# Down matrices: the low weight part of a plain slot in one VectorE operation

### What is the reference?

```python
# block 1
h = rmsnorm(x, norm_mlp_pre[l])
f = jnp.square(jax.nn.relu(h @ w_ff1[l])) @ w_ff2[l]
x = x + rmsnorm(f, norm_mlp_post[l])
...
# block 2
m = rmsnorm_2(h, norm_mlp[l]) @ w_up[l]
h = h + jnp.square(jax.nn.relu(m)) @ w_down[l]
```

### What was edited?

The two subtractions of 1024 columns, each behind its own half of the rounding, become one of 2048 columns behind both halves, which counts `split_ready` up by two.

```diff
                     V.tensor_tensor(x_low, pair_of(r), x_high.bitcast(f32), ALU.subtract).then_inc(chunk_ready, 1)
-                    for half_ in range(2):
-                        w = slice(SLOT // 2 * half_, SLOT // 2 * (half_ + 1))
-                        dve.wait_ge(rounded, 2 * (SPLIT0[name] + PAIRS * h + r) + half_ + 1)
-                        V.tensor_tensor(split_slot(wl_t, k)[:, w], ring_slot(n)[:, w], split_slot(wh_t, k)[:, w].bitcast(f32),
-                                        ALU.subtract).then_inc(split_ready, 1)
+                    dve.wait_ge(rounded, 2 * (SPLIT0[name] + PAIRS * h + r) + 2)
+                    V.tensor_tensor(split_slot(wl_t, k), ring_slot(n), split_slot(wh_t, k).bitcast(f32),
+                                    ALU.subtract).then_inc(split_ready, 2)
```

### Where does the old version spend its time?

How to read it: one execution, slowest core, us unless ns; L and a number is a source line. 1 busy time by engine, 2 the same in 40 slices (tenths; PEclk the granted TensorE clock), 3 DMA queues, 4 the chain that set the end, 5 groups by cost and what they waited for, 6 DMA issues and landing times.

```text
span 2220.9 us, 32913 instructions
## 1 busy us (share of the span) xinstructions
PE 2198.2 (99%) x13144; PEld 1895.6 (85%) x13144; DVE 1612.1 (73%) x2012; ACT 1162.6 (52%) x1687; POOL 93.2 (4%) x66
## 2 busy tenths in 40 slices
PE   8999999999999999999999999999999999999998
PEld 8888988888888888888898988888888888888887
DVE  6878565665454599899886578847454547998997
ACT  6433465543443466566664466646434345665664
POOL 0553000000000000000000000000000000000000
PEclk9999999999999999999999999999999999999999
DMA  8364445565556566668654533455556555666663
GB/s 328 120 154 160 152 134 212 166 190 189 189 188 189 186 194 207 195 205 262 197 162 144 171 115 98 138 196 163 185 189 189 189 189 174 216 198 198 210 199 113
DMA packets 169923, 402.65 MB, mean 181 GB/s; under 512 B 15296, under 2 KB 30912, under 8 KB 165968
## 3 DMA queue, kind: packets, MB, share of 16 engines
q1 hardware_dynamic: 158496, 394.83, 55.3%
q10 hardware_dynamic: 11312, 6.22, 1.2%
HBM read 398.90 MB, written 2.13 MB: 181 GB/s over the span
## 4 chain that ended last, share of the span: by engine, by line
PE 96%; DVE 2%; ACT 1%; issue 0%; DMA 0%; ACTq 0%; DVEq 0%
PE ps L768 21%; PE ps L773 11%; PE ps L840 7%; PE ps L841 7%; PE ps L842 7%; PE ps L657 5%; PE ps L665 3%; PE ps L854 3%; PE ps L855 3%; PE ps L856 3%; PE ps L666 3%; PE ps L667 3%; PE ps L1069 2%; PE ps L1071 2%; PE ps L1070 2%; PE ps L679 2%
## 5 line engine op out<-in xcount | busy, mean ns | idle before, releaser
L2484 DVE TENSOR_TENSOR w_low<-raw_weights,w_high 128x1024 fp32r<-128x1024 f32 (+1 forms) x403 | 474.2, 1215 | 421.4 <-ACT w_high L1572 418.1
L1572 ACT ACTIVATE w_high<-raw_weights 128x1024 fp32r<-128x1024 f32 (+1 forms) x378 | 377.3, 1046 | 408.3 <-PE ps L773 280.2
L768 PE MATMUL ps<-x_split,w_high 128*128 128x512 f32 x2048 | 494.1, 391 | 1.7 <-DVE x_split L2472 1.7
L768 PEld LDWEIGHTS ps<-x_split,w_high 128*128 128x128 f32 x2048 | 374.6, 188 | 74.2 <-issue 3.0
L773 PEld LDWEIGHTS ps<-x_split,w_low 128*128 128x128 f32 x2048 | 265.8, 191 | 12.1
L773 PE MATMUL ps<-x_split,w_low 128*128 128x256 f32 x2048 | 269.4, 283 | 0.0
L840 PE MATMUL ps<-w_high,x_split 128*128 128x512 f32 x672 | 261.9, 390 | 0.1
L841 PE MATMUL ps<-w_low,x_split 128*128 128x512 f32 x672 | 261.5, 389 | 0.0
L842 PE MATMUL ps<-w_high,x_split 128*128 128x512 f32 x672 | 261.4, 389 | 0.0
L2569 DVE TENSOR_TENSOR w_low<-raw_weights,w_high 128x1024 fp32r<-128x1024 f32 x168 | 197.8, 1219 | 1.1 <-ACT w_high L1673 1.0
L1673 ACT ACTIVATE w_high<-raw_weights 128x1024 fp32r<-128x1024 f32 x168 | 167.6, 1046 | 0.0
(11 more groups left out here) (378 smaller groups left out, 3664.8 us busy)
## 6 DMA issues: line engine op xcount, KB each, us to landing
raw_weights<-in_w_ff SPq DMA_DIRECT2D x128, 1024.0 KB, 5.4
raw_weights<-in_w_up SPq DMA_DIRECT2D x64, 1024.0 KB, 5.2
raw_weights<-in_w_down SPq DMA_DIRECT2D x64, 1024.0 KB, 5.5
raw_weights<-in_w_in SPq DMA_DIRECT2D x62, 1024.0 KB, 5.5
raw_weights<-in_w_out SPq DMA_DIRECT2D x32, 1024.0 KB, 4.9
raw_weights<-in_w_mem_kv SPq DMA_DIRECT2D x7, 1024.0 KB, 14.7
residual<-in_xT SPq DMA_DIRECT2D x2, 2048.0 KB, 13.6
region<-t_table ACTq DMA_DIRECT2D x1, 3072.0 KB, 18.9
```

Of the source, the lines that this page charges most:

```text
L768: nc.tensor.matmul(hidden_ps(g)[:, c], w[:, P * c:P * c + P], xs[:, kt], start=(kt == 0), stop=False, skip_group_check=True)
L1572: nc.scalar.activation(split_slot(wh_t, k)[:, r], ring_slot(n)[:, r], ACT.Copy).then_inc(rounded, 1)
L2484: V.tensor_tensor(split_slot(wl_t, k)[:, r], ring_slot(n)[:, r], split_slot(wh_t, k)[:, r].bitcast(f32), ALU.subtract).then_inc(split_read ...
```

### How fast was the old version?

| | |
|---|---|
| median of three runs | 2222.5 us (2222.1 to 2223.85) |
| the profiled execution's own time | 2222.66 us |
| its span in the profile | 2220.9 us |
| TensorE matmul busy | 2198.2 us (99%) |
| TensorE weight load busy | 1895.6 us (85%) |
| VectorE busy | 1612.1 us (73%) |
| ScalarE busy | 1162.6 us (52%) |
| mean granted clock of TensorE | 0.999 |
| DMA, mean over the span | 181 GB/s |

### What did the forecast say?

TensorE was taken to bound the kernel, VectorE's saving moving no end; two starts at 0.6 us and a few tenths at the ends of passes were summed to +1.0 us, giving 2223.5 us, range 2221.0 to 2226.5 us.

### Faster or slower?

Change in run time: +0.12%.

The changed kernel takes 2225.42 us (median of 22 runs, 2224.85 to 2226.73) against 2222.7 us (22 runs, 2222.1 to 2224.31): +2.72 us, a ratio of 1.0012 with a 95% interval of 1.0007 to 1.0018. It is slower, by less than 0.2%. The profiled execution of the changed kernel has a span of 2224.0 us, 3.1 us more than before.

What follows compares the result with a forecast made beforehand.

Steps and rivals of the forecast that it cites:

- the first half of the mechanism: Plain slots of the down matrices: VectorE, which used to start while ScalarE rounded the second half, starts later, adding latency.
- VectorE's saved time would move no end: 84 plain slots: TensorE does not wait for VectorE, so nearly all the saved time becomes idle time.
- The amount, 12.5 us: VectorE time saved over 84 plain slots: 149 ns each, two operations of 1219 ns becoming one of 2289 ns.
- the second slot of each down matrix would start about 0.6 us later: Second slot, first down matrix: one operation from 789.7 would end at 792.0, so the slot starts about 0.6 us later.
- two starts at 0.6 us: Term of the sum: two slot starts, each 0.6 us later, counted towards the total of +1.0 us.
- a few tenths at the ends of passes: Ends of passes: a few tenths of a us of delay, counted towards the total of +1.0 us.
- the last but one slot of the last pass: VectorE would begin about 1 us later than 2192.86 and end near 2196.2, about when TensorE comes.
- The strongest way to a slower kernel: Some 37 of 84 plain slots: the later end stalls TensorE 0.6 us each, about 22 us, giving 2245 us.
- as the forecast said of most of them: Plain slots other than the tight ones: most are rounded well ahead.

### Why was the prediction right, and where a term was too small?

The forecast was no change by 0.2%, a little slower: 2223.5 us, with 2221.0 to 2226.5 us as the range. Measured were 2225.42 us, +2.72 us where the forecast had +1.0 us. The direction and the first half of the mechanism held, a later start that TensorE has to wait for. The larger half of the loss came by a way that the forecast did not have, a delay carried through VectorE's row of work to a later slot; that the time still lay within the range is owed to the width of the range.

The main cause is the later start. VectorE used to begin a slot's low part while ScalarE was still rounding the second half; in the change it waits for both. At two slots of each down matrix TensorE has no slack for that and stands still longer: the second slot of the matrix and the first slot of its second pass. TensorE's idle times in the two matrices, six in all, grew from 2.14 to 4.78 us, and the two matrices from 669.72 to 672.54 us together. The wide operation is not the cause: with two narrow operations that both wait for the whole rounding the kernel took 2226.35 us. With the two half waits put back at three slots of each matrix (the second, and the last two of the first pass), and 78 of the 84 operations left wide, the matrices took 669.40 us, 0.3 us less than before the change, and the kernel 2223.03 us.

Point by point:

- That VectorE's saved time would move no end was right: 6.4 us of busy time went (1612.1 to 1605.7 us), and the end did not come earlier. The amount, 12.5 us, was wrong by a factor of two. It came from 149 ns a slot, two operations of 1219 ns less one of 2289 ns, but two consecutive operations overlap: the pair occupies 2.35 to 2.36 us in the timeline, the wide one 2.29 us, so 0.07 us is saved a slot. The Trainium skill has this in "Vector Engine (DVE) Microarchitecture Reference", section 5.2: about 75 ns per instruction after queue overlap; this trace's 0.07 us agrees.
- That the second slot of each down matrix would start about 0.6 us later was right: its idle time grew by 0.69 us in both. 0.24 and 0.22 us came back at slot 6, where VectorE was late before at the end of a row of its own work, and its shorter operations help.
- The sum did not hold by its own terms: two starts at 0.6 us and a few tenths at the ends of passes are 1.2 us and those tenths, not 1.0 us.
- "A few tenths at the ends of passes" is the term that was mis-sized. Slot 0 of the second pass lost 0.83 us in the first matrix and 0.89 us in the second, 1.72 us in all, more than half of the loss. The forecast had looked at the last but one slot of the last pass, where the wait grew as foretold (0.26 to 1.27 us) but TensorE's loads show no idle time behind it. The same slot of the first pass was not read: behind it VectorE has the combination, the last slot and the sums for the next pass in one unbroken row, so a delay is carried some 12 us on to the first slot of the second pass, which was already 0.45 us late in the first matrix and 0.32 us in the second.
- Two waits stand in that row, in the last but one slot and in the last slot of the first pass, and either alone is enough. With the half waits put back at the first of them only (and at the second slot of the matrix), the idle time at the first slot of the second pass, 1.28 us in the changed kernel's first matrix, stayed at 1.11 us, with the other only at 1.12 us; with both it fell to 0.45 us, the value of before. The second did not show in the changed kernel's trace, since the first delay covered it.
- The strongest way to a slower kernel, a stall of 0.6 us in some 37 slots and 2245 us, did not come: TensorE waits longer only before two slots of each matrix. At 75 of the 84 plain slots VectorE does not wait for the rounding even now, as the forecast said of most of them, and five of the nine waits that it has, up to 1.27 us long, cost TensorE nothing.

The Trainium skill says in "DVE: scalar operands, raw-bit mode, write accounting and state across instructions", section 5, that VectorE's queue is one in-order queue. The carried delay agrees: 1.01 us more waiting at the last but one slot of the first pass was 0.83 us more idle time of TensorE two slots on, and the row between, with its three joined operations, took almost 0.2 us less.

### What carries over to other kernels?

Joining two operations that each follow half of a producer saves a fixed cost at each one (0.07 us here) and gives up the overlap with the second half (0.7 to 1.0 us here); it pays only where the producer is well ahead, so join per place, not per loop. What that gained here was small: 0.3 us in the two matrices of one profiled execution, and nothing that the median shows. Look for the price behind an unbroken row of the in-order engine, as far as that row goes: what ends it may be several operations from the new wait, and two waits in one row hide each other, so undoing either alone shows little (here 1.06 to 1.12 us of idle time instead of 1.28 and 1.21 us). On an engine without slack at that point, moving work behind the stalled slot moves the stall, and here made it larger: with 3.2 us of sums put behind the first slot the kernel took 2231.25 us.

### What did the hardware show that was not expected?

After the 2.67 us without a weight load that moving the sums brought (2.28 us idle for the matmuls), TensorE's granted clock fell: in the 3.4 us behind it was 0.54 of full speed, so mostly the lower level of 1.2 GHz, with matmuls of 512 columns 0.42 to 0.43 us apart instead of 0.227 us; then it was 1.00 again. The windows view of that kernel (the clock is the third number from the end):

```profile
961.30:964.70 3.40, 3.40 (x9) 2.68 (x10) 3.40 (x4) 3.40 (x5) 0.00 (x0) 0.54 0.65 157
965.00:970.00 5.00, 5.00 (x24) 4.12 (x23) 5.00 (x6) 1.52 (x3) 0.00 (x0) 1.00 0.65 203
```

It was so in the second matrix too (0.56 from 2053.1 to 2057 us), and it is part of why this kernel lost 8.8 us in the two matrices: 5.5 us of them are idle time, and about eight matmuls 0.2 us further apart, twice, are 3.2 us more by estimate. Behind the 0.95 to 1.28 us of idle time in the changed kernel the matmuls kept their spacing.

The length of the idle time is not all that counts, though. Between the two matrices TensorE waits 1.0 us among short matmuls in all these kernels. Behind that wait the clock stayed at 1.00 in the profile of the kernel before, and was at 0.50 in that of the kernel with half waits at three slots, with no edit near; the traces do not show why. First before, then that kernel:

```profile
1381.00:1386.00 5.00, 5.00 (x41) 4.62 (x40) 4.97 (x8) 2.30 (x7) 0.09 (x1) 1.00 0.13 51
```

```profile
1381.00:1386.00 5.00, 5.00 (x25) 4.44 (x22) 4.96 (x8) 2.31 (x8) 0.00 (x0) 0.50 0.10 38
```
"TensorE: Matmul & The Clock Gate" in the Trainium skill gives 426.7 ns between matmuls of 512 columns at the lower clock (section "Wait — 56ns, not 53.3ns?"); the 0.42 to 0.43 us here agree with it, and the 215.7 ns it gives for the higher clock are 5% less than the 0.227 us here, where every matmul has a weight load of its own.
